# The first layer's mixer output product as seven half-size products instead of eight

**Profile.** The page is one execution under the profiler, slowest core; times in us unless marked ns, Lnnn a source line. Parts: engine busy times, 40 slices in busy tenths (PEclk is TensorE's granted clock), DMA queues, the critical chain, the costliest instruction groups (busy, mean ns, idle before and its releaser), DMA issues.

```text
span 3067.3 us, 60479 instructions
## 1 busy us (share of the span) xinstructions
PE 2993.9 (98%) x27466; PEld 1671.8 (55%) x27466; DVE 1081.5 (35%) x2326; ACT 642.9 (21%) x1253; POOL 3.0 (0%) x7
## 2 busy tenths in 40 slices
PE   8999999999999999999999999999999999999997
PEld 3479844445446887434589857874333343333332
DVE  4777542444216332017787425431010010110101
ACT  3333310444212111002333206621000000000000
POOL 0000000000000000000000000000000000000000
PEclk9999999999999999999999999998999999999999
DMA  7100033111314433222000243448989989989994
GB/s 276 55 3 4 17 137 130 56 62 56 110 58 134 137 110 85 76 94 79 29 4 4 99 157 104 138 170 317 408 339 354 405 338 369 386 337 406 351 364 192
DMA packets 188629, 532.91 MB, mean 174 GB/s; under 512 B 6096, under 2 KB 80080, under 8 KB 171088
## 3 DMA queue, kind: packets, MB, share of 16 engines
q1 hardware_dynamic: 187296, 524.77, 45.9%
q0 software_dynamic: 1072, 4.19, 0.4%
HBM read 526.85 MB, written 2.10 MB: 172 GB/s over the span
## 4 chain that ended last, share of the span: by engine, by line
PE 94%; DVE 4%; ACT 1%; DMA 1%; issue 0%; SPq 0%; DVEq 0%; ACTq 0%
PE bank L506 75%; PE bank L716 10%; PE bank L1162 8%; PE bank L1061 1%; PE bank L1337 1%; DMA WR<-in_low_first 1%; DVE RS L2298 0%; ACT ar L1470 0%; DVE WR L2199 0%; DVE RS L2094 0%; DVE WR L2181 0%; PE bank L1326 0%; ACT L1470 0%; DVE ar L2155 0%; DVE ar L2153 0%
## 5 line engine op out<-in xcount | busy, mean ns | idle before, releaser
L506 PE MATMUL bank<-AT,WR 128*128 128x512 f32 (+1 forms) x1728 | 663.8, 535 | 5.2 <-ACT AT L1470 3.7
L1470 ACT ACTIVATE ar<-bank 128x512 f32<-128x512 f32 (+2 forms) x346 | 171.9, 502 | 1815.2 <-PE bank L506 1546.3
L506 PEld LDWEIGHTS bank<-AT,WR 128*128 128x128 f32 x1728 | 323.1, 191 | 289.3 <-issue 274.4
L506 PE MATMUL bank<-WR,ar 128*32 128x512 f32 (+1 forms) x4464 | 446.4, 555 | 0.7 <-DVE ar L2562 0.7
L506 PE MATMUL bank<-ar 128*32 128x512 f32 (+6 forms) x3990 | 431.6, 509 | 8.0 <-ACT ar L1470 5.4
L506 PEld LDWEIGHTS bank<-ar 128*32 128x32 f32 (+3 forms) x3990 | 174.8, 124 | 245.0 <-issue 233.5
L506 PEld LDWEIGHTS bank<-WR,ar 128*32 128x32 f32 x4464 | 142.1, 110 | 282.6 <-issue 281.5
L716 PE MATMUL bank<-WR 64*64 64x64 f32 (+1 forms) x5952 | 197.0, 220 | 4.6 <-DVE WR L2181 2.1
L716 PEld LDWEIGHTS bank<-WR 64*64 64x64 f32 (+1 forms) x5952 | 183.7, 135 | 24.5 <-issue 15.1
L1470 ACT ACTIVATE WR<-bank 128x512 f32<-128x512 f32 (+1 forms) x224 | 129.9, 594 | 283.5 <-PE bank L716 218.8
L506 PE MATMUL bank<-ar,WR 128*128 128x512 f32 x400 | 175.5, 593 | 0.6 <-issue 0.6
(11 more groups left out here) (288 smaller groups left out, 2738.6 us busy)
## 6 DMA issues: line engine op xcount, KB each, us to landing
WR<-in_moe_w_down SPq DMA_DIRECT2D x27, 2048.0 KB, 13.6
WR<-in_ada_w SPq DMA_DIRECT2D x20, 2048.0 KB, 8.0
ar<-in_moe_w_down SPq DMA_DIRECT2D x20, 2048.0 KB, 12.6
WR<-in_w_in SPq DMA_DIRECT2D x18, 2048.0 KB, 8.9
WR<-in_moe_w_gate SPq DMA_DIRECT2D x18, 2048.0 KB, 14.1
WR<-in_moe_w_up SPq DMA_DIRECT2D x15, 2048.0 KB, 13.2
WR<-in_moe_w_up SPq DMA_DIRECT2D x18, 1536.0 KB, 7.8
WR<-in_moe_w_gate SPq DMA_DIRECT2D x15, 1536.0 KB, 7.5
```

Source lines behind the costliest of these rows:

```text
L506: return pe.matmul(o, lhsT, rhs, start=first, stop=last)
L1470: return act.activation(out, in_, func, **k)
```

**Old kernel.**

- median of 3 runs: 3068.01 us (3067.03 to 3070.18)
- the profiled execution's own time: 3069.11 us
- its span: 3067.3 us
- PE busy (matmul): 2993.9 us, 98%
- DVE busy (VectorE): 1081.5 us, 35%
- ACT busy (ScalarE): 642.9 us, 21%
- mean granted TensorE clock: 0.991
- chain that ended last: PE 94%, DVE 4%, ACT 1%, DMA 1%

**Computes.**

```python
def merge(ya, yb, yc, gate_cols):
    gates = jax.nn.sigmoid(gate_cols.astype(jnp.float32)).astype(ya.dtype)
    g_a, g_b, g_c = _split(gates, (D_MODEL, D_MODEL, D_MODEL))
    merged = g_a * (ya @ lp['proj_swa']) + g_b * (yb @ lp['proj_rwkv']) + g_c * (yc @ lp['proj_diff'])
    return merged @ lp['w_out']
...
h_lat = h_lat + mod_l[2] * rmsnorm(m_l, post_mix_g[layer])
h_ctx = h_ctx + mod_c[2] * rmsnorm(m_c, post_mix_g[layer])
```

**Modification.** The input, the weights and the output are each cut into two by two blocks: two halves of the input features, two halves of the tokens, and for each pair of output blocks its two columns of weights. Seven products of sums and differences of these blocks (four matmuls of 256 columns each) replace eight, for each of four pairs of output blocks. VectorE forms the sums of the tokens once (`out_sums4`, in `AT`) and those of the weights for each pair (in `YA` and `YB`), some of them between the merge steps. ScalarE copies partial products out of PSUM, and VectorE adds them to later ones. The first of the seven products waits for the first four merged blocks only. The second layer keeps the old form.

```diff
+class Halved:
+    def __init__(self, sem, name, K, reuse, raw, weight_sum, half, token_sum):
+        self.K, self.reuse = K, reuse
+        self.raw, self.weight_sum, self.half, self.token_sum = raw, weight_sum, half, token_sum
+        self.done, self.copied = sem(name + "_half_products"), sem(name + "_halves_copied")
+        self.added, self.squared = sem(name + "_halves_added"), sem(name + "_squares_ready")
+        self.weights_ready, self.tokens_ready = sem(name + "_weight_sums_ready"), sem(name + "_token_sums_ready")
+        self.weights, self.banks = {}, {}
...
+        out_part = ar[:, 13824:14592]
+        out_sums4 = AT[:, :, :].rearrange("p k t -> p (k t)").rearrange("p (i k t) -> p i k t", i=4, k=4)
...
+        OUT = Halved(sem, "mixer_output", 4, 2,
+                     lambda p, f, h: OUT.weights[p][0][2][:, 4 * h:4 * h + 4, 256 * (p % 2) + 128 * f:256 * (p % 2) + 128 * f + 128],
+                     lambda p, i: weight_sums4[p % 2][:, i, :, :],
+                     lambda h, s_, k: MG[:, 4 * h + k, H * s_:H * s_ + H],
+                     lambda i, k: out_sums4[:, i, k, :])
...
                 release(V_)
-                pe.wait_ge(V_.free, V_.jobs[("merge", l, 2, KT - 1)])
+                if l:
+                    pe.wait_ge(V_.free, V_.jobs[("merge", l, 2, KT - 1)])
+                squared = lambda k: ((OUT.squared, k + 1) if l == 0 else (A.free, A.jobs[(("wo", l, k // 4), k % 4)]))
                 def summed(n):
                     if n in (2, 4, 6):
-                        pair_summed(("mix", l), c0, n - 2, SQ, HM["mix"], lambda k: (("wo", l, k // 4), k % 4), l == 1)
+                        pair_summed(("mix", l), c0, n - 2, lambda k: SQ[:, k, :], lambda k: HM["mix"][:, k, :], squared, l == 1)
                     if n == 0 and l == 1:
                         shift_products()
                     if n == 1 and l == 1:
                         shift_turned()
-                for j in range(2):
+                if l == 0:
+                    halves_banks(OUT)
+                    pe.wait_ge(A.free, A.made)
+                    pe.wait_ge(V_.free, V_.jobs[("merge", l, 2, 3)])
+                    for p in range(4):
+                        if p % 2 == 0:
+                            at = landed()
+                            pe.wait_ge(*at)
+                            w = arrive().rearrange("p (k n) -> p k n", k=KT)
+                        OUT.weights[p] = [at + (w,)]
+                        halved(OUT, p, None if p else (V_.free, V_.jobs[("merge", l, 2, KT - 1)]),
+                               (lambda: summed(2 * p)) if p else None)
+                        if p % 2:
+                            W.released.append((OUT.done, 7 * p + 7))
+                    pe.wait_ge(OUT.added, 12)
+                for j in range(2 if l else 0):
                     pe.wait_ge(*landed())
                     w = arrive().rearrange("p (k n) -> p k n", k=KT)
                     feature_major(w, 4, c0, A, ("wo", l, j), src=MG, beside=lambda i: summed(4 * j + i))
                     release(A)
                 ada_product(l, 10)
-                pair_summed(("mix", l), c0, KT - 2, SQ, HM["mix"], lambda k: (("wo", l, k // 4), k % 4), l == 1)
+                pair_summed(("mix", l), c0, KT - 2, lambda k: SQ[:, k, :], lambda k: HM["mix"][:, k, :], squared, l == 1)
                 S.start(("gap", l))
                 sums_turned(("mix", l), c0)
                 ada_product(l, 11)
                 spread(("mix", l), c0, 0)
                 if l == 0:
                     spread(("mix", l), c0, 1)
+            def halved(h, p, first=None, beside=None):
+                x, y, z = [b[:, 0:H] for b in h.banks[p]]
+                def product(out, lhs, rhs, opened=False):
+                    for k in range(h.K):
+                        last = pe.matmul(out, lhs[:, k, :], rhs(k), start=not opened and k == 0, stop=k == h.K - 1,
+                                         skip_group_check=opened)
+                    last.then_inc(h.done, 1)
+                if p >= 2:
+                    pe.wait_ge(h.squared, 2 * p - 2)
+                product(x, h.raw(p, 0, 0), lambda k: h.half(0, 0, k))
+                if first:
+                    pe.wait_ge(*first)
+                if p:
+                    pe.wait_ge(h.added, 3 * p - 2)
+                product(y, h.raw(p, 0, 1), lambda k: h.half(1, 0, k))
+                pe.wait_ge(h.weights_ready, 4 * p + 2)
+                if p == 0:
+                    pe.wait_ge(h.tokens_ready, 2)
+                pe.wait_ge(h.copied, 4 * p + 1)
+                product(x, h.weight_sum(p, 1), lambda k: h.token_sum(1, k), True)
+                if beside:
+                    beside()
+                if p:
+                    pe.wait_ge(h.added, 3 * p)
+                product(z, h.weight_sum(p, 0), lambda k: h.token_sum(0, k))
+                pe.wait_ge(h.weights_ready, 4 * p + 4)
+                if p == 0:
+                    pe.wait_ge(h.tokens_ready, 3)
+                pe.wait_ge(h.copied, 4 * p + 2)
+                product(x, h.weight_sum(p, 2), lambda k: h.token_sum(2, k), True)
+                pe.wait_ge(h.copied, 4 * p + 3)
+                product(z, h.weight_sum(p, 3), lambda k: h.half(1, 1, k), True)
+                if p == 0:
+                    pe.wait_ge(h.tokens_ready, 4)
+                if len(h.weights[p]) > 1:
+                    pe.wait_ge(*h.weights[p][1][0:2])
+                pe.wait_ge(h.added, 3 * p + 2)
+                product(x, h.raw(p, 1, 1), lambda k: h.token_sum(3, k), True)
+            def halves_banks(h):
+                other = V_.banks[(V_.made + 1) % 3]
+                for p in range(4):
+                    h.banks[p] = (A.banks[0] if p % 2 == 0 else other, A.banks[1], A.banks[2])
...
+            def halves_out(h, MO, SQ, part):
+                for p in range(4):
+                    x, y, z = [b[:, 0:H] for b in h.banks[p]]
+                    if p:
+                        act.wait_ge(h.added, 3 * p)
+                    for n, bank, at in ((1, x, 0), (3, x, 1), (4, z, 2)):
+                        act.wait_ge(h.done, 7 * p + n)
+                        f(part[:, H * at:H * at + H], bank, ACT.Copy).then_inc(h.copied, 1)
+                    act.wait_ge(h.added, 3 * p + 2)
+                    f(SQ(2 * p + 1)[:, H:T], MO[:, 2 * p + 1, H:T], ACT.Square)
+                    act.wait_ge(h.added, 3 * p + 3)
+                    f(SQ(2 * p), MO[:, 2 * p, :], ACT.Square).then_inc(h.squared, 1)
+                    act.wait_ge(h.done, 7 * p + 7)
+                    f(MO[:, 2 * p + 1, 0:H], x, ACT.Copy).then_inc(h.copied, 1)
+                    f(SQ(2 * p + 1)[:, 0:H], x, ACT.Square).then_inc(h.squared, 1)
             def copies(l, c0, sq, which):
-                for k in range(KT):
+                if (which, l) == ("mix", 0):
+                    halves_out(OUT, MO, lambda k: SQ[:, k, :], out_part)
+                for k in range(0 if (which, l) == ("mix", 0) else KT):
...
-            def both_norms(c0, ci, cn, old):
+            def output_weights(h, p):
+                for at in h.weights[p]:
+                    dve.wait_ge(*at[0:2])
+                if p >= h.reuse:
+                    dve.wait_ge(h.done, 7 * (p - h.reuse) + 6)
+                r, o = h.raw, h.weight_sum
+                v(TT(o(p, 0), r(p, 1, 1), r(p, 1, 0), ALU.add), h.weights_ready)
+                v(TT(o(p, 1), o(p, 0), r(p, 0, 0), ALU.subtract), h.weights_ready)
+                v(TT(o(p, 3), r(p, 0, 1), o(p, 1), ALU.subtract), h.weights_ready, wait=False)
+                v(TT(o(p, 2), r(p, 0, 0), r(p, 1, 0), ALU.subtract), h.weights_ready, wait=False)
+            def halves_joined(h, p, which, old, MO, part):
+                x, y, z = [b[:, 0:H] for b in h.banks[p]]
+                p1, p12, p2 = [part[:, H * i:H * i + H] for i in range(3)]
+                f1, f2, a, b = 2 * p, 2 * p + 1, slice(0, H), slice(H, T)
+                dve.wait_ge(h.copied, 4 * p + 1)
+                dve.wait_ge(h.done, 7 * p + 2)
+                v(TT(MO[:, f1, a], y, p1, ALU.add), h.added, wait=False)
+                dve.wait_ge(h.copied, 4 * p + 3)
+                dve.wait_ge(h.done, 7 * p + 5)
+                v(TT(MO[:, f2, b], x, p2, ALU.add), h.added, wait=False)
+                dve.wait_ge(h.done, 7 * p + 6)
+                v(TT(MO[:, f1, b], z, p12, ALU.add), h.added)
+                v(TT(HM[which][:, f1, :], old[:, f1, :], MO[:, f1, :], ALU.mult), hm_ready, wait=False)
+                v(TT(HM[which][:, f2, b], old[:, f2, b], MO[:, f2, b], ALU.mult), wait=False)
+                if p + h.reuse < 4:
+                    output_weights(h, p + h.reuse)
+                dve.wait_ge(h.copied, 4 * p + 4)
+                v(TT(HM[which][:, f2, a], old[:, f2, a], MO[:, f2, a], ALU.mult), hm_ready, wait=False)
+            def both_norms(c0, ci, cn, old, MO=MO):
...
+                if l == 0:
+                    sum_weights(1)
```

(32 more changed lines are left out.)

**After the run.** Run time stayed within half a per cent, down by 0.14%.

| | before | changed |
|---|---|---|
| median | 3068.59 us (20 runs, 3066.1 to 3071.32) | 3064.08 us (20 runs, 3060.77 to 3068.56) |
| ratio to before | | 0.9986, 95% interval 0.9979 to 0.9992 |
| profiled execution, its span | 3069.11 us, 3067.3 us | 3063.34 us, 3060.7 us |

What follows compares the result with a forecast made beforehand. TensorE was taken to bound the output product and later stages; 6.8 us from fewer columns plus the covered 1.60 us gap made 8.4 us, 3068.0 - 8.4 = 3059.6 us. Predicted 3059.8 us, range 3058.2 to 3063.2.

Steps and rivals of the forecast that it cites:

- The product itself: First layer's mixer output product: 112 products of 256 columns replace 64 of 512 columns, taking 6.8 us less.
- the earlier start: Start of the output product: the first product reads blocks 0 to 3 alone, covering TensorE's idle 1.60 us.
- VectorE's additions: Weight and token sums during the merge steps: VectorE idles 2.02 us in every step of 3.43 us, enough for early ones.
- ScalarE's copies: First layer's output product: copies of 256 columns out of the banks hide behind whole products of 1.74 us.
- The second token sum: VectorE, output product: ends near 860.5 us; the product needing it can start at 860.9, some 0.4 us to spare.
- The slower way: Output product: accumulations wait for copies and additions, 0.6 us at 28 group starts, 16.8 us, giving 3076 us; slower chance 0.03.
- Later stages are bound by TensorE, so the gain should reach the end: Stages behind the output product: TensorE bounds them, so the whole 8.4 us should reach the kernel's end.
- The clock: Theory B of the experiments: more stretches at half clock, 1.7 us each, give the time back; no chance stated.

**Why the prediction was wrong.**

The forecast was 3059.8 us, from a sum that gave 8.4 us gained; measured are 3064.08 us, 4.5 us gained, outside the range of 3058.2 to 3063.2. The main cause is that TensorE stands for 2.0 us and more near the end of the kernel, because the added instructions moved its last code: the runs show the stall come and go with the number of instructions ahead of it. That TensorE waits there for a piece of its own code is my reading of the packets' times; no record names it.

- **The product itself, right.** The forecast said that 112 products of 256 columns at 0.435 us, in place of 64 of 512 at 0.87 us, save 6.8 us, and that the first product fills an idle 1.60 us. The work from the merge products to the end of the product took 87.94 us before and takes 79.63 us: 8.31 us less, with no idle row inside it. Of this the products are 6.5 us (55.5 us before, 49.0 us after, without the pair sums) and the earlier start 1.8 us. VectorE's additions (0.42 us each) and ScalarE's copies (0.39 us) hide as forecast. The second token sum, which the forecast called the tightest point with 0.4 us to spare, is ready 0.6 us early; the tightest point was another, the last merged block, which comes just as the first product ends and costs 0.04 us.
- **The slower way, not taken.** That accumulations wait for their copies, 0.6 us at each of 28 group starts, was held unlikely, and none waits.
- **"Later stages are bound by TensorE, so the gain should reach the end": the step that failed.** It took no account of what the added instructions do to the code behind them. The changed kernel's trace led by 9.08 us some 20 us before the end (1.51 us of it from ahead of the changed stage), and by 6.56 us behind TensorE's last pair sum. There TensorE stands for 2.00 us with its data ready. The change adds 201 instructions to TensorE's program, and these move the code behind the last branch. The trace has packets of 16,384 bytes, one to 255.8 of TensorE's instructions, and one such packet lands 1.45 us before TensorE goes on.
- **The main cause, shown from both sides.** With 55 more instructions that do nothing, which make the shift 256, one packet's worth by the counts, and so would put the last code back where it stood in a piece, the changed kernel took 3060.41 us instead of 3065.06 us, and the stall was gone from the trace. With 201 such instructions the kernel before took 3071.97 us instead of 3068.99 us, and the stall of 2.02 us stood in its trace. With the last code at the same position in both kernels, by these counts, the seven products are worth 3068.99 - 3060.41 = 8.6 us where there is no stall, and 3071.97 - 3065.06 = 6.9 us where there is one. The sum said 8.4 us; each set of runs spreads over 3 to 6 us, so the 6.9 us don't contradict it. Only shifts of 201 and of 256 instructions were tried: that 201 matters and 256 does not fits pieces of 256, and no run tried another shift.
- **The size of the loss varies.** From the transposes ahead of the last pair sum to VectorE's copy of that sum, it takes 6.2 to 6.3 us in the three traces without the stall, and 8.82, 8.86 and 10.44 us in the three with it. The trace with 10.44 us (the changed kernel run again) also had to wait longer behind the branch itself: TensorE's record of the branch is 5.27 us long there, and 3.4 to 3.5 us in the five others. In that trace two instruction packets were fetched 0.4 us apart around the branch and took 1.7 and 2.3 us, where the last two packets in the other traces take 0.9 to 1.4 us. Its pair sum, begun late, also ran at half clock (1.92 us instead of 1.19 us for its first twelve records). That the piece ahead of the branch got in the way of the one behind it fits these records, but was not tested.
- **A part without a place.** The measured time of an execution exceeds its span by a median of 2.5 us in the changed kernel, 2.1 us in the kernel before with 201 instructions more, and 1.8 us in the kernel before and in the changed one with 55 more. So the two kernels with the stall have 0.3 and 0.7 us more than the others. This lies outside the span, where the profile can't place it. The 2.5 us of the trace and these 0.7 us make 3.2 of the 3.9 us by which the gain fell short of 8.4 us; the rest is less than the uncertainty of the measured gain, whose interval is 2.5 to 6.4 us.

The clock was the rival cause and fell: the first trace of the kernel before and the first of the changed kernel both hold 41.0 us at half clock ahead of the last stretch, and 55 instructions that do nothing moved the median by 4.65 us with 37.5 us at half clock there in both traces.

**What to carry to other kernels.**

A saving of a few microseconds in a long unrolled program was lost here in part, 2.5 us of 8.3 us, at a place that the change doesn't touch, when 201 added instructions shifted the code behind them. The sign is a wait in the trace that "issue" ends, at a place where the trace before has none: here 2.00 us inside the last pair sum. It stood behind a branch that skips code, so look there first, and test it with instructions that do nothing; here 55 of them, which brought the shift from 201 to 256, took the stall away. Before two forms of a kernel are compared by a few microseconds, see whether one of them has such a stall: here the gain was 4.5 us by the bare times and 8.6 us with the last code at the same position.

**What the runs showed of the hardware.**

- TensorE's record of a branch over 10,180 instructions is 3.4 to 3.5 us long in five traces, 5.27 us in one. In the five, a packet of the instruction queue (the target's, as I read it) starts 1.0 to 1.1 us after the record does and takes 0.9 to 1.0 us, and the record ends 1.4 to 1.5 us after it has landed. Most of this is hidden here, since ScalarE ends the squares that the pair sum reads only 0.3 to 0.4 us before the record ends. The records of ScalarE's and VectorE's branches at the same place are 45 and 72 ns long in all six traces.
- In those five traces the next packet is fetched 3.10 to 3.14 us after that one. In the three traces where the pair sum stops after its twelfth record, it goes on 1.2 to 1.6 us after the last packet has landed.
- TensorE stood still inside a sum with its data ready: in these rows the chain of waits (start, length, work) of the changed kernel shows it at work, then 2.00 us of nothing, then at work in the same sum. A packet of the instruction queue is fetched from 3043.52 to 3044.67 us, across the start of that stretch.

```profile
3042.93 1.19 PE bank L525 x12
3044.12 2.00 issue
3046.12 1.08 PE bank L525 x4
```

- 55 increments of a semaphore between matmuls cost nothing that can be seen: the 132 records of the down product among which they stand take 56.89 us with them and 56.89 us in both traces of the changed kernel without them. 1,800 us further on the trace with them is at 3038.93 us, the two without them are at 3038.97 and 3038.40 us.
